# Spacing the casts of the expert weights over the program, loading constants on two queues, and copying the rotary key once

## The edit

1. The 96 casts to `WEB` are put into a list and issued one by one by `cast_step`, each behind a wait of the GpSimd queue for the matmuls emitted so far: every eighth attention step (first sequence: from step 64 on), every sixth round of P6 of the first sequence, every fifth round of P2 of the second sequence; what is left goes out before the full barrier ahead of the experts.
2. The constants go out on the queues of ACT, SP and POOL in another order; both barriers are gone, and one job `j_cons` behind the first four transposes waits for all constants.
3. Rows 64 to 96 of the two key buffers are filled once per sequence (two copies of 2048 columns) and no longer for each head and each group of 512 columns.

```diff
-        S.barrier()
         tTok = T()
...
-        S.barrier()
+        def j_cons():
+            S.op("dve", tCons, [tC], lambda: nc.vector.memset(ones_f[:], 1.0))
...
-        for dst, src in ((qn, qn_d), (kvn, kvn_d), (convw, convw_d), (convb, convb_d), (dtb, dtb_d),
-                         (a_bc, alog_d), (dcol, dcol_d), (ncol, ncol_d), (rb, rb_d)):
-            ld("sp", dst[:], src[:, :])
+        for dst, src in ((a_bc, alog_d), (convw, convw_d), (convb, convb_d), (tri_f, tri_d), (negmask, negmask_d[:, 0:128]), (dtb, dtb_d),
+                         (qn, qn_d), (kvn, kvn_d), (dcol, dcol_d), (ncol, ncol_d)):
+            ldc("act", dst[:], src[:, :], slots="sp")
+        for dst, src in ((tstart, tstart_d), (ecap, ecap_d), (Crun, ecap_d), (ident_f, ident_d), (thr, thr_d), (pcol, pcol_d), (rb, rb_d)):
+            ldc("sp", dst[:], src[:, :])
...
+        def cast_step():
+            if webq:
+                S._wait("pool", "pe", S.cnt["pe"])
+                o_, i_ = webq.pop(0)
+                S.dma("pool", out=o_, in_=i_, writes=[T()], slots="cast")
...
             while run or jobs:
+                rnd += 1
+                if rnd % 5 == 0 and s > 0:
+                    cast_step()
...
-            if s == 0 and stop_after is None:
-                for e in range(NEXP):
...
-                    S.dma("pool", out=gu[:, :, 0:256], in_=wg_d[e].rearrange("(k p) f -> p k f", p=128), writes=[T()], slots="cast")
...
+            for i in range(2):
+                S.op("dve", [tKpe], [tK[i]], lambda: nc.vector.tensor_copy(out=kT[i][64:96, :], in_=kpe[64:96, :]))
...
-                    S.op("dve", [tKpe], [tk], lambda: nc.vector.tensor_copy(out=k_h[64:96, cols], in_=kpe[64:96, cols]))
...
             for i in range(-LOOK, NI + LAG):
+                if i >= 0 and i % 8 == 4 and (s > 0 or i >= 64):
+                    cast_step()
...
             while t_ < NT or rnd % 3:
+                if rnd % 6 == 0 and s == 0:
+                    cast_step()
...
         if stop_after is None:
+            while webq:
+                cast_step()
             S.barrier(full=True)
```

More of the change, by code:

```diff
@@ L355, in build, with ldc @@
             stage_load(i)
[L356 to L365, removed]
+        tCons, tIdx0 = [], T()
+        def ldc(q, dst, src, slots=None):
+            t_ = T()
+            S.dma(q, out=dst, in_=src, writes=[t_], slots=slots)
+            tCons.append(t_)
@@ L366, in build @@
+        S.dma("pool", out=ident_bf[:], in_=ident_d[:, :], writes=[tC])
         S.op("dve", [], [tRk], lambda: nc.vector.memset(H[:, 0:2048], 0.0))
         S.op("dve", [], [tRk], lambda: nc.vector.memset(v3(H[:, 0:2048], 2)[:, :, 0:1], float(OOB)))
-        S.dma("sp", out=IDX.rearrange("(p j) o -> p (j o)", p=128), in_=H[:, 0:2048], reads=[tRk], writes=[T()])
-        ld("pool", cc[:], cc_d[:, :])
-        ld("pool", ss[:], ss_d[:, :])
-        for dst, src in ((qn, qn_d), (kvn, kvn_d), (convw, convw_d), (convb, convb_d), (dtb, dtb_d),
-                         (a_bc, alog_d), (dcol, dcol_d), (ncol, ncol_d), (rb, rb_d)):
-            ld("sp", dst[:], src[:, :])
@@ L374, in build @@
-        ld("pool", v3(rw[:], 36), rw_d.rearrange("(k p) c -> p k c", p=128))
-        S.barrier()
-        tTok = T()
[L377 to L381, removed]
@@ L382, in build @@
-        S.op("dve", [tC], [tC], lambda: nc.vector.tensor_scalar_mul(out=a_bc[:], in0=a_bc[:], scalar1=-1.0))
-        S.barrier()
+        for dst, src in ((a_bc, alog_d), (convw, convw_d), (convb, convb_d), (tri_f, tri_d), (negmask, negmask_d[:, 0:128]), (dtb, dtb_d),
[3 more added lines that the diff above has]
+            ldc("sp", dst[:], src[:, :])
@@ new lines, in build @@
+        S.dma("sp", out=IDX.rearrange("(p j) o -> p (j o)", p=128), in_=H[:, 0:2048], reads=[tRk], writes=[tIdx0])
+        ldc("pool", cc[:], cc_d[:, :])
+        ldc("pool", ss[:], ss_d[:, :])
+        ldc("pool", su_bf[:], su_d[:, :])
+        ldc("pool", v3(rw[:], 36), rw_d.rearrange("(k p) c -> p k c", p=128))
+        tTok = T()
+        def j_cons():
+            S.op("dve", tCons, [tC], lambda: nc.vector.memset(ones_f[:], 1.0))
+            S.op("dve", [], [tC], lambda: nc.vector.memset(ones_bf[:], 1.0))
+            for k in range(2):
+                S.op("dve", [tC], [tTok], lambda: nc.vector.tensor_copy(out=v3(tokg[:], 4)[:, :, 2 * k:2 * k + 1], in_=tstart[:, 0:GT].unsqueeze(2)))
+            S.op("act", [tC], [tC], lambda: nc.scalar.activation(out=a_bc[:], in_=a_bc[:], func=AF.Exp))
+            S.op("dve", [tC], [tC], lambda: nc.vector.tensor_scalar_mul(out=a_bc[:], in0=a_bc[:], scalar1=-1.0))
+            yield
@@ L624, in p2_open @@
                 late += [cast[("x", t_)] for t_ in range(4)] + [cast[("w", 0, i)] for i in range(4)]
-                late += [j_trans(t_) for t_ in range(4)]
+                late += [j_trans(t_) for t_ in range(4)] + [j_cons()]
                 for tg in range(NG):
@@ L653, in p2_open @@
                         load_win_group=load_win_group)
+        webq = []
+        if stop_after is None:
+            for e in range(NEXP):
+                rows = slice(e * 128, (e + 1) * 128)
+                gu = WEB[rows, 0:4096].rearrange("p (k f) -> p k f", k=8)
+                webq += [(gu[:, :, 0:256], wg_d[e].rearrange("(k p) f -> p k f", p=128)), (gu[:, :, 256:512], wu_d[e].rearrange("(k p) f -> p k f", p=128)),
+                         (WEB[rows, 4096:6144].rearrange("p (k f) -> p k f", k=2), wd_d[e].rearrange("(k p) f -> p k f", p=128))]
+        def cast_step():
[3 more added lines that the diff above has]
+                S.dma("pool", out=o_, in_=i_, writes=[T()], slots="cast")
         P = p2_open(0)
+        alias([P["tZ"]], [tRk])
         P["load_win_group"](0)
@@ L661, in build @@
                 P["late_loads"]()
-            run, jobs = [], P["early"] + P["late"] if s == 0 else P["late"]
+            run, jobs, rnd = [], P["early"] + P["late"] if s == 0 else P["late"], 0
             while run or jobs:
+                rnd += 1
+                if rnd % 5 == 0 and s > 0:
+                    cast_step()
                 if jobs and len(run) < 6:
@@ L688, in build @@
                               writes=[tXC[(s2, tt)]], slots="cast")
-            if s == 0 and stop_after is None:
-                for e in range(NEXP):
-                    rows = slice(e * 128, (e + 1) * 128)
-                    gu = WEB[rows, 0:4096].rearrange("p (k f) -> p k f", k=8)
-                    S.dma("pool", out=gu[:, :, 0:256], in_=wg_d[e].rearrange("(k p) f -> p k f", p=128), writes=[T()], slots="cast")
-                    S.dma("pool", out=gu[:, :, 256:512], in_=wu_d[e].rearrange("(k p) f -> p k f", p=128), writes=[T()], slots="cast")
-                    S.dma("pool", out=WEB[rows, 4096:6144].rearrange("p (k f) -> p k f", k=2), in_=wd_d[e].rearrange("(k p) f -> p k f", p=128), writes=[T()], slots="cast")
             if stop_after == "P2":
@@ L1366, in xa_tail @@
                     S.dma("pool", out=IDX[:, :], in_=tokg[:, gt * 4 + 2 * k:gt * 4 + 2 * k + 2], out_off=posX[:, gt * 2 + k:gt * 2 + k + 1], bound=NXS - 1,
-                          reads=[tTok, tPx])
+                          reads=[tTok, tPx, tIdx0])
                 yield
```

## The program it belongs to

```python
proj = x @ w_in                      # (B, 2048, 1960): c_q | c_kv | k_rope | z | xBC | dt
q_nope, q_pe = split(rms_norm(c_q) @ w_q_up)       # 8 heads, 64 + 32
k_nope, v    = split(rms_norm(c_kv) @ w_kv_up)
k_pe  = rope(k_rope)                 # one rotary key, SHARED by the 8 heads
k_full = concat([k_nope, broadcast(k_pe)])
attn  = softmax(chunk_causal(q_full @ k_full.T * scale)) @ v
ssd   = gated_norm(ssd_scan(silu(conv(xBC)), dt, -exp(a_log)) + d * xs, silu(z))
h = LN(alpha*h + concat(attn, ssd) @ w_out)
h = LN(alpha*h + cross_attention_4heads(h, mem))   # mem: 256 tokens, xwk and xwv project it
h = LN(alpha*h + sum over the 2 chosen of 32 experts of gate * ((silu(t@w_gate) * (t@w_up)) @ w_down))
```

## Where the time went without the edit

| what | value |
|---|---|
| median of 3 runs | 2744.0 us |
| profiled execution's own time, and its span | 2741.95 us, 2740.9 us (core 3) |
| PE busy, mean granted clock on core 3 | 1915.5 us (70%), 0.872 |
| DVE, ACT, POOL busy | 1689.5 us (62%), 1287.9 us (47%), 356.0 us (13%) |
| the queue of the casts (q0) | 110.65 MB, 30.9% of 16 engines' span |
| chain that ended last | DVE 39%, PE 27%, DMA 17%, ACT 9%, issue 5% |
| in the chain, of all lines | DMA arenaW<-WEB 5%, lng<-DWB_xwv 4%, lng<-DWB_xwk 4% |
| attention stage, first and second sequence | begins at 236 and 1317 us |
| last matmul of P6 (L1200), first and second sequence | starts at 906.7 and 1839.2 us |

### Its profile

How to read it: one execution, slowest core, us unless ns; L and a number is a source line. 1 busy time by engine, 2 the same in 40 slices (tenths; PEclk the granted TensorE clock), 3 DMA queues, 4 the chain that set the end, 5 groups by cost and what they waited for, 6 DMA issues and landing times.

```text
span 2740.9 us, 36447 instructions; the slowest of 8 cores (2710.2 to 2740.9 us)
## 1 busy us (share of the span) xinstructions
PE 1915.5 (70%) x10152; PEld 852.1 (31%) x10152; DVE 1689.5 (62%) x4043; ACT 1287.9 (47%) x2562; POOL 356.0 (13%) x411
## 2 busy tenths in 40 slices
PE   3786774444766787769577777778861788889765
PEld 1332222222323333334233333233320333333221
DVE  2567884334838488656888788594886322222289
ACT  1464664224655555347366666665541233333233
POOL 1021211111100011010000000000111222222261
PEclk9897896667889999889687997999995899999898
DMA  8399999999994112330000100500000776873395
GB/s 168 79 113 107 105 110 118 115 122 115 106 155 134 46 70 80 91 85 1 8 1 1 43 20 1 200 31 28 20 24 25 250 260 229 281 239 110 120 291 187
DMA packets 201710, 293.98 MB, mean 107 GB/s; under 512 B 55923, under 2 KB 136307, under 8 KB 196368
## 3 DMA queue, kind: packets, MB, share of 16 engines
q0 software_dynamic: 102944, 110.65, 30.9%
q1 hardware_dynamic: 84896, 156.09, 17.9%
q10 hardware_dynamic: 13680, 24.91, 2.4%
HBM read 420.85 MB, written 129.65 MB: 201 GB/s over the span
## 4 chain that ended last, share of the span: by engine, by line
DVE 39%; PE 27%; DMA 17%; ACT 9%; issue 5%; SPq 2%; another core or an unknown queue 0%; DVEq 0%; POOL 0%; ACTq 0%; POOLq 0%
PE ps L1574 6%; DMA arenaW<-WEB 5%; DMA lng<-DWB_xwv 4%; PE ps L482 4%; DMA lng<-DWB_xwk 4%; DVE arenaK L574 3%; ACT arenaA L793 3%; DVE arenaH L1179 2%; DVE arenaH L1177 2%; PE ps L1590 2%; PE ps L1303 2%; DVE arenaW L885 2%; SPq L118 2%; PE ps L806 2%; PE ps L785 2%
## 5 line engine op out<-in xcount | busy, mean ns | idle before, releaser
L793 ACT ACTIVATE arenaA<-ps 128x512 bf16<-128x512 f32 (+3 forms) x640 | 318.7, 543 | 31.3 <-PE ps L806 27.4
L785 PE MATMUL ps<-arenaA 96*128 96x512 bf16 (+3 forms) x640 | 252.7, 399 | 79.6 <-ACT arenaA L793 28.1
L482 PE MATMUL ps<-arenaA,arenaW 128*128 128x512 bf16 (+1 forms) x1088 | 260.6, 401 | 47.0 <-DVE arenaA L494 17.0
L1574 PE MATMUL ps<-arenaW,arenaK 128*128 x760 | 249.9, 388 | 51.9 <-issue 29.7
L806 PE MATMUL ps<-arenaA 128*128 128x512 bf16 (+3 forms) x640 | 250.8, 395 | 43.0 <-DVE arenaA L796 23.1
L1578 DVE TENSOR_TENSOR arenaK<-arenaK,ps 128x256 bf16<-128x256 f32 x95 | 40.0, 421 | 314.8 <-ACT arenaK L1577 309.1
L123 POOL DMA_INDIRECT IDX<-tokg,posX x64 | 63.2, 987 | 1251.7 <-DVE posX L1364 988.8
L482 PEld LDWEIGHTS ps<-arenaA,arenaW 128*128 128x128 bf16 (+1 forms) x1088 | 113.4, 106 | 182.6 <-issue 44.2
L1577 ACT ACTIVATE arenaK<-ps 128x256 f32<-128x256 f32 x95 | 36.6, 385 | 250.9 <-PE ps L1574 232.6
L1594 ACT ACTIVATE arenaK<-ps,xgate 128x1024 bf16<-128x1024 f32 x95 | 106.0, 1116 | 92.8 <-PE ps L1590 90.3
L123 POOL DMA_INDIRECT arenaK<-XB,xidx x95 | 95.4, 1004 | 353.4 <-PE ps L1568 312.2
(11 more groups left out here) (319 smaller groups left out, 4123.1 us busy)
## 6 DMA issues: line engine op xcount, KB each, us to landing
arenaW<-WEB SPq DMA_DIRECT2D x98, 1536.0 KB
YS<-arenaK ACTq DMA_DIRECT2D x95, 256.0 KB
WEB<-wg POOLq DMA_DIRECT2D x32, 512.0 KB, 83.4
WEB<-wu POOLq DMA_DIRECT2D x32, 512.0 KB, 87.1
WEB<-wd POOLq DMA_DIRECT2D x32, 512.0 KB, 82.4
arenaH<-x SPq DMA_DIRECT2D x32, 512.0 KB
H2D<-arenaH SPq DMA_DIRECT2D x16, 512.0 KB
out<-arenaH SPq DMA_DIRECT2D x16, 512.0 KB
```

What stands on the lines that cost most here:

```text
L482: S.op("pe", list(tXT[tg * 4:tg * 4 + 4]) + [tWinL[wt]], bank_.toks, lambda: [nc.tensor.matmul(bank_.ap[0:M, :], lhs_fn(k), actT[:, k, tg ...
L785: S.op("pe", [tQ[hp], tK[hp]], b_.toks, lambda: nc.tensor.matmul(b_.ap[:, c0:512], kT[hp][0:96, kj * 128:(kj + 1) * 128], qT[hp][0:96, g * ...
L793: S.op("act", b_.toks, [tpt], lambda: nc.scalar.activation(out=pt[:, c0:512], in_=b_.ap[:, c0:512], func=AF.Exp, scale=SCALE))
L1574: S.op("pe", [tXst[ti % 3], tLd[96 + ti] if ti < 4 else tLd[ti - 3]], bg.toks, lambda: [nc.tensor.matmul(bg.ap, xst[ti % 3][:, k, :], W[:, ...
```

## Measured

Change in run time: -5.3%.

The kernel after took 2602.12 us (median of four runs, 2594.03 to 2622.24), beside 2749.95 us for the kernel before (four runs, 2743.49 to 2758.49). The ratio is 0.9472, with a 95% interval from 0.9406 to 0.9537: 5.3% faster. The profiled execution took 2597.01 us, and its spans on the eight cores are 2557.5 to 2596.0 us.

What follows compares the result with a forecast made beforehand. It took TensorE's in-order waits for loads behind casts in the first attention as the bound. Sum: 2744 - 105 - 20 + 12 + 8 - 10 - 6 = 2623 us, between 2575 and 2665; faster 0.95, same 0.03, slower 0.02.

Steps and rivals of the forecast that it cites:

- The mechanism: First sequence's attention: TensorE stands in order behind memory-projection chunks and layer norm parameters while casts fill the DMA engines; 124 us excess.
- The wait in attention: First sequence's attention, 552 us against 428 us in the second: 105 of the 124 us excess expected back.
- The hand-over to P6: After the first sequence's attention, 50 us against 11 us in the second: 20 of some 25 us expected back.
- The second sequence, forecast to pay 12 us in its attention and P2: About 40 casts in its attention and some 13 in its P2 were expected to cost 12 us.
- The leftovers: About three casts left over before the full barrier were expected to cost up to 8 us.
- The start: Without the barriers transposes begin earlier, input weights stay limited by DMA: 10 of the 33 us expected back.
- The rotary key: 64 copies of 0.285 us become 4 of perhaps 1.1 us: 14 us of DVE, 6 on the path.
- The strongest way to the other side: Second sequence's chunk loads and P2 inputs queue behind casts, giving back 124 us; leftovers and ACT issue eat the rest: 2750 us.

## Looking back

### Why the prediction was right, and which of its terms were off

**The main cause.** In the attention of the first sequence TensorE stood in its fixed order behind sixteen 256 KB chunks of the memory projection's weights, because up to 16 casts of 1 MB each kept the DMA engines full. The stretch in which the chunks are used took 244.8 us on core 3 before and 104.4 us after, with the same 574 matmuls: 140 of the 159 us by which this core became faster. Over eight cores the median is 136 of 149 us. TensorE's own idle time that ended with the landing of a chunk was 107 to 134 us per core before and nothing after (126.5 us on core 3), and its 574 matmuls there needed 21.6 us less at a granted clock of 0.93 in place of 0.67. That it is the chunks, not the DMA load as such, is shown by the stretches on both sides: at DMA shares of 1.03 and 1.06 they took 183.6 and 130.6 us before, and 182.4 and 132.2 us after at shares of 0.63 and 0.54 (core 3). Forecast were 2623 us, between 2575 and 2665; measured were 2602 us. The mechanism held. The difference of 21 us is nearly that of one term, the gain in the first attention, which was forecast 25 us too small (median of the cores). Two other misses cancel by luck: the loss in the second sequence was forecast some 8 us too large, the cost of the leftovers some 8 us too small. The forecast also counts from 2744 us, where the kernel before has a median of 2750 us over four runs.

**The wait in attention, forecast at 105 us, was undersized.** The forecast took the difference between the attention of the two sequences, 552 against 428 us, as all that could be won, and left 19 of the 124 us for casts still in the way. Measured on core 3 were 140.0 us (median of eight cores 130.3). Both halves were wrong. The second sequence is no floor: outside the chunk stretch it had been 7.1 and 7.5 us slower than the first on core 3 (190.7 against 183.6 us, 138.1 against 130.6), so the excess inside the stretch was 138.9 us. Over eight cores the medians are 2.5 us ahead of the chunks, with two cores the other way, and 7.0 us behind them, on all cores. And nothing of it was left: with casts at a DMA share of 0.58 the stretch took 104.4 us, against 105.9 us in the second sequence before, which had none. The forecast also called the busy times of the two stages equal on every engine; that holds for all but GpSimd, which was busy for 82.4 us in the first, with issuing casts, and not at all in the second.

**The hand-over to P6, forecast at 20 us,** gave 17.6 us on core 3 and 15.8 us on core 0 (median of eight 16.7, from 4.5 to 25.8). The waits for the layer norm's parameters did not go, though. The chain of waits of core 3 after still has both, 39.1 us in sum against 37.6 us before:

```profile
630.45 15.87 DMA lng<-lnp
646.40 23.21 DMA lnb<-lnp
669.70 1.24 DVE arenaH L1193
```

They start 19 us before the last score matmul (649.3 us) and so hide behind it in part; before they began at 795.6 us, 0.2 us after it. Layer norm began 38.0 us after the last score matmul before and 20.4 us after it now, which is the 17.6 us. The engines were no emptier there: the DMA share of the stage is 0.94, and the casts' queue has 63.2% of the engines. The last steps of attention are short, so casts paced by steps bunch up: eight went out between 621 and 652 us, and the nine issued from 630 us to 700 us landed after 45 to 52 us (medians), not 7. So the size was about right, and the picture of an emptier queue was not.

**The second sequence, forecast to pay 12 us in its attention and P2, paid nothing there that can be seen.** Its attention took 425.2 us against 434.7 us although 40 casts now go out in it. The stage with P7 of the first and P2 of the second sequence changed by -9.2 us on one core and +7.3 us on another (median of eight -0.1). What paid was P6 of the second sequence, which the forecast left out: it became longer on every core, by 2.2 to 10.9 us (median 4.1), and its DMA share went from 0.11 to 0.46 on core 3, with the bunch of casts from the end of attention ahead of it. In attention the casts are issued some 6 to 16 us apart up to its last steps and land in 5 to 6 us (medians), and no chunk is waited for.

**The leftovers, forecast as three casts and up to 8 us, were four and cost 15.5 us.** From the last scatter of tokens to the first gather of the experts' rows core 3 took 31.9 us before and 47.4 us after. The queue of GpSimd after, the chain of waits after, and then the chain of the kernel before at the same place (start, us, what):

```profile
1912.72 0.98 POOL L123 DMA_INDIRECT IDX<-tokg,posX  x1 [0.27 <-issue]
1913.67 0.79 POOL L118 DMA_DIRECT2D WEB<-wd  x1
1914.42 0.96 POOL L118 DMA_DIRECT2D WEB<-wg  x1
1915.33 0.92 POOL L118 DMA_DIRECT2D WEB<-wu  x1
1916.19 0.75 POOL L118 DMA_DIRECT2D WEB<-wd  x1
```

```profile
1916.19 14.24 DMA WEB<-wd
1930.74 0.28 DVE arenaA L1465
```

```profile
2089.46 2.16 DMA IDX<-tokg,posX
```

The casts are issued behind the last scatter, 3.5 us after it the last one is out, and the full barrier waits 14.2 us for it, where it had waited 2.2 us for the scatter. These 12.1 us and the 3.5 us of issuing are the cost. The term had the right place and the wrong size: 8 us for three casts is under 3 us each, and it was given no source. The rest of the stage from P6 to the experts hardly moved (17.4 us in all on core 3, median of eight 17.2).

**The start, forecast at 10 us,** gave 6.1 us on core 3 and 10.2 on core 0 (median of eight 9.7), and it took the way that was forecast: transposes began earlier, and input weights held the projection back. The first transpose moved from 36.2 to 16.6 us, and the first matmul of the projection from 43.2 to 46.1 us, later: the chain has it behind a load of further weights issued at 33.3 us. SyncE's queue stood for 10.0 us at its fifth load and for 8.6 us at the first constant behind the loads. The gain came later, where 12.3 us of waiting for input weights at 62 us are gone from core 3's chain; by the first dt (112.5 us before, 106.1 us after) it was all there.

**The rotary key, forecast at 6 us, cannot be told apart.** Sixty-four copies of 285 ns became four of 681 ns (18.2 against 2.7 us of VectorE), where 1.1 us each had been estimated. The attention of the second sequence lost 9.5 us on core 3, and its VectorE busy time 10.3 us, of which the copies explain 7.8. Its TensorE busy time fell too, from 323.6 to 315.2 us, at a higher granted clock. In the first sequence, which lost the same copies, the stretches ahead of the chunks and behind them changed by -1.2 and +1.6 us. So that the shorter time of the second attention comes from the key is possible and not shown.

**The strongest way to the other side** was that the second sequence's chunks would queue behind the casts as the first's had. It did not happen: each cast waits for the matmuls emitted so far and lands in 6 to 7 us, where 16 at a time had needed 80 us each. The casts' queue had 94.8% of the engines in the chunk stretch of the first sequence before and 38.1% after, and the chunk stretch of the second sequence took 101.8 us against 105.9. The Trainium skill ("DMA: Bandwidth & Descriptors", section "Queues, rings and completion order") says that each DMA engine takes turns between queues, packet by packet. That would make a chunk slower with the casts' queue filled, however deep, but would not let it stand behind all 16 casts. The rows agree as far as they go: in the chunk stretch before, the chunks' queue passed 16596 packets beside 35848 of the casts, and a pair of chunks was waited for 21 to 38 us where a cast needed 80. So a chunk was not held until the 16 casts ahead of it had landed. No run here separates how many casts are under way from whether any are.

### What to carry to other kernels

Copies that nobody needs soon should not go out in one burst at the place where they become possible, if something later on an in-order engine loads in small pieces. Here it was enough to pace them by the progress of an engine, so that mostly one was under way. Look for stages with a DMA share near 0 to put them into. To size such a change, cut the stage where the loads begin and end and compare each stretch with its twin; the difference of whole stages hides that other stretches differ the other way. Look also at where the paced steps become short, for there the copies bunch up again: at the end of attention casts took 45 to 52 us to land. And count what a pacing scheme leaves over before a full barrier: four casts left there gave back 15.5 us.

### What the runs showed of the hardware that was not expected

In this kernel a full DMA load cost nothing where no engine waited for a load. In the stretch of the first attention ahead of the chunks, at a DMA share of 1.03 with 106 GB/s, 647 matmuls and 403 VectorE instructions took 183.6 us on core 3; at a share of 0.01 the same work took 190.7 us in the second attention. The busy times of VectorE were 160.8 and 161.5 us, although GpSimd had 38 instructions beside it, for issuing casts. Over eight cores the two ranges are the same, 183.6 to 190.5 and 184.8 to 190.8 us.

The length of that stretch goes with the granted clock. Over the eight cores, both sequences and both kernels it took 182.4 to 184.8 us wherever the clock was 0.83 or 0.84, and 188.6 to 190.7 us wherever it was 0.74 to 0.76. The clock followed neither the DMA share nor the sequence. On core 3 the sequence with the idle DMA engines had the lower one, 0.76 against 0.84, but after the change the second sequence had the higher one on five of eight cores. Why a core gets one or the other, these traces do not tell.

On VectorE a copy of 32 partitions took 283 to 289 ns for 512 bfloat16 columns and 678 to 684 ns for 2048. From these two, 0.258 ns is the price of a column and 153 ns that of an instruction. The Trainium skill ("VectorE: DVE Perf Modes", section "The TRN2 errata — SBUF-src ops pay a fixed extra latency per instruction") gives about 693 ns for a bfloat16 copy of 2048 elements; the trace has 681 and agrees. So a copy of 512 columns pays more than half of its time for being an instruction.
